# One activation table set for exponential and logarithm, and a first norm whose roots are multiplied in behind the transpose

### Which function is being tuned?

```python
def rmsnorm(x, g):                                   # x: (1, 256, 1024)
    y = x * lax.rsqrt(jnp.mean(x * x, axis=-1, keepdims=True) + RMS_EPS)
    return y * g

def hybrid_layer(x, rel_bias, g_pre, ...):           # first block
    h = rmsnorm(x, g_pre)
    proj = h @ w_in                                  # 1024 -> 6144
    ...
    log_f = jax.nn.log_sigmoid(f_pre)                # gates of the mLSTM, 4 heads

def stick_breaking_attention(q, k, v):               # second block, 8 heads of 64
    for blk in range(seq_len // Q_BLOCK):
        z = jnp.einsum("bhqd,bhkd->bhqk", qb, kb) * scale
        causal = s_idx[None, :] < t_idx[:, None]
        log_beta = jax.nn.log_sigmoid(z)
        log_1m = jnp.where(causal, jax.nn.log_sigmoid(-z), 0.0)
        suffix = lax.cumsum(log_1m, axis=3, reverse=True) - log_1m
        a = jnp.where(causal, jnp.exp(log_beta + suffix), 0.0)
        outs.append(jnp.einsum("bhqk,bhkd->bhqd", a, vb))
```

### What does the change do?

Two calls put a table set by hand that holds exponential and logarithm both: ahead of the gates, and in the mixer ahead of the first exponential.

At the head, the identity is loaded by ScalarE's queue as its first load. TensorE turns the raw token tiles as they land, and the first group of vectors between the two tiles. VectorE makes a diagonal matrix of each tile's reciprocal roots, a matmul of ones with it spreads the roots over all partitions, ScalarE copies them out of PSUM (`row_rstd`), and VectorE alone takes the eight turned blocks out, multiplying by gain and root at once. Before, VectorE and ScalarE took four blocks each. The first projection waits for the blocks two by two (`fresh="pre"`) and no longer for all of them.

```diff
--- before.py
+++ after.py
@@ -418,6 +418,8 @@
 
         relrep = U(6, HEADS1, 512)
         relw = logit[:, 0:2, :].rearrange("p a (b n) -> p (a b) n", n=P)
+        row_diag = nrm[:, 0, 0:2 * P].rearrange("p (a b) -> p a b", a=2)
+        row_rstd = nrm[:, 0, 2 * P:2 * P + S]
         mix1 = U(2, 16, S)
         relbias = U(6, HEADS1, 384)
         qT, kT, vt = U(12, 8, S), U(0, 8, S), U(10, NT, D)
@@ -506,7 +508,6 @@
                 sp.dma_start(xres[:, t, :], A["x"].rearrange("a (t p) d -> p (a t) d", p=P)[:, t, :]).then_inc(c.sem(f"x_in{t}"), 16)
             for dst, src in vload[0][1]:
                 sp.dma_start(dst, src).then_inc(c.sem("vrows_in0"), 16)
-            sp.dma_start(consts[:, 0:2 * P], A["consts"][:, 0:2 * P]).then_inc(c.sem("ident_in"), 16)
             base = [None]
 
             def piece(key, *loads):
@@ -836,11 +837,22 @@
                 done(nc.tensor.transpose(ps[b][:, 0:r], vrows[g][0:r, :], ident[0:r, 0:r]), "vec", g)
 
             pe.wait_ge(c.sem("ident_in"), 16)
-            columns_of(0)
-
-
-            turn_x("pre")
-            turned("pre")
+            banks = [J.fill(pe, "pre", q) for q in range(KC // 2)]
+            for t in range(NT):
+                pe.wait_ge(c.sem(f"x_in{t}"), 16)
+                for k in range(KC):
+                    last = nc.tensor.transpose(ps[banks[k // 2]][:, k % 2 * S + t * P:k % 2 * S + (t + 1) * P],
+                                               xres[:, t, k * P:(k + 1) * P], ident)
+                    if t == NT - 1 and k % 2:
+                        done(last, "pre", k // 2)
+                if t == 0:
+                    pe.wait_ge(c.sem("vrows_in0"), 16 * len(vload[0][1]))
+                    nc.tensor.transpose(acc[1][:, 0:vload[0][0]], vrows[0][0:vload[0][0], :], ident[0:vload[0][0], 0:vload[0][0]])\
+                        .then_inc(c.sig("first_rows_turned").sem, 1)
+            for t in range(NT):
+                pe.wait_ge(*c.at("row_diag", t))
+                last = mm(acc[0][:, t * P:(t + 1) * P], ones, row_diag[:, t, :], start=True, stop=True)
+            last.then_inc(c.sig("rows_spread").sem, 1)
 
             def ada_columns(*places):
 
@@ -858,7 +870,7 @@
                     b = J.fill(pe, "ada", ADA[x])
                     done(mm(ps[b][:, :], ones, adasum[x % 4], start=True, stop=True), "ada", ADA[x])
 
-            cols_T("b1p", "w_in", 4096)
+            cols_T("b1p", "w_in", 4096, fresh="pre")
             cols_T("b1p", "w_in", 4608)
             for g in range(1, 4):
                 columns_of(g)
@@ -1591,6 +1603,7 @@
             f = nc.scalar.activation
 
 
+            act.dma_start(consts[:, 0:2 * P], A["consts"][:, 0:2 * P]).then_inc(c.sem("ident_in"), 16)
             act.dma_start(relb[0:32, :], A["rel_bias"]).then_inc(c.sem("rel_in"), 16)
             act.wait_ge(*c.at("exponent"))
             do(f(st[:, 62:63], st[:, 63:64], ACT.Sqrt))
@@ -1640,13 +1653,9 @@
             def columns_of(g):
                 copy(vcol[:, g, 0:vload[g][0]], ("vec", g), vload[g][0])
 
-            act.wait_ge(*J.emptied("vec", 0))
-            for q in (1, 3):
-                act.wait_ge(*J.full("pre", q))
-                for j in range(2):
-                    k = 2 * q + j
-                    do(f(hT[:, k, :], ps[J.bank("pre", q)][:, j * S:(j + 1) * S], ACT.Copy, scale=vec("g_pre", k)),
-                       J.free("pre", q) if j else None)
+            act.wait_ge(*c.at("rows_spread"))
+            do(f(row_rstd, acc[0][:, 0:S], ACT.Copy), c.sig("rows_taken"))
+            act.wait_ge(*c.at("first_columns"))
             do(f(ccol[:, :], vcol[:, vat["c_2"][0], vat["c_2"][1]:vat["c_2"][1] + KC], ACT.Silu), c.sig("c_act"))
 
             for q in range(16, 20):
@@ -1672,6 +1681,7 @@
                 act.dma_start(lamv[:, i, :], everywhere(A[name], H64)).then_inc(c.sem("small_in"), 16)
             act.dma_start(rw[:, :, :], A["sw_router_3"][0].rearrange("(k p) n -> p k n", p=P)).then_inc(c.sem("rw_in"), 16)
 
+            act.preload_act_table_set("natural_log_exp_and_others")
             act.wait_ge(*c.at("gates_in"))
             do(f(lg[:, :, 0:4], gl[:, :, 4:8], ACT.Abs))
             do(f(lg[:, :, 4:8], lg[:, :, 0:4], ACT.Exp, scale=-1.0))
@@ -2291,10 +2302,19 @@
             dve.wait_ge(c.sem("x_in0"), 16)
             do(v.tensor_tensor_reduce(junk[:, :], xres[:, 0, :], xres[:, 0, :], 1.0, 0.0, ALU.mult, ALU.add, st[:, 0:1]), c.sig("squares_v", "pre"))
             dve.wait_ge(c.sem("x_in1"), 16)
+            dve.wait_ge(*c.at("first_rows_turned"))
+            do(v.tensor_copy(vcol[:, 0, 0:vload[0][0]], acc[1][:, 0:vload[0][0]]), c.sig("first_columns"))
+            dve.wait_ge(c.sem("ident_in"), 16)
             for t in range(NT):
-                invert("pre", t)
-                for h in range(2):
-                    scale_x("pre", t, h)
+                r = invert("pre", t)
+                do(v.tensor_scalar(row_diag[:, t, :], ident, r, None, ALU.mult), c.sig("row_diag", t))
+            dve.wait_ge(*c.at("rows_taken"))
+            for q in range(KC // 2):
+                b = bank("pre", q)
+                for j in range(2):
+                    k = 2 * q + j
+                    do(v.scalar_tensor_tensor(hT[:, k, :], b[:, j * S:(j + 1) * S], vec("g_pre", k), row_rstd, ALU.mult, ALU.mult),
+                       J.free("pre", q) if j else None)
             def ada_sum(*places):
 
                 for x in places:
@@ -2326,8 +2346,6 @@
                         o = 8 * {0: 0, 1: 1, 3: 2, 4: 3}[part] + 4 * half
                         do(v.tensor_tensor(modc[:, o:o + 4], b[:, 0:4], vcol[:, ga, ra + 4 * g:ra + 4 * g + 4], ALU.add), J.free("ada", g))
 
-            do(v.tensor_copy(vcol[:, 0, 0:vload[0][0]], bank("vec", 0)[:, 0:vload[0][0]]), J.free("vec", 0))
-            gains("pre", lambda k: vec("g_pre", k), every=2)
 
             def conv(ks):
```

### Where does the old version spend its time?

One profiled execution on the slowest core, in us unless ns is written; L12 is line 12 of the kernel. 1 busy time (PEld: TensorE's weight loads), 2 busy tenths in 40 slices (PEclk: granted clock), 3 DMA queues, 4 the chain that ended last, 5 costly groups with the idle time before them and its releaser, 6 DMA issues.

```text
span 2156.9 us, 30232 instructions
## 1 busy us (share of the span) xinstructions
PE 2087.5 (97%) x10504; PEld 1704.7 (79%) x10504; DVE 1565.1 (73%) x2095; ACT 1249.5 (58%) x1624; POOL 17.8 (1%) x31
## 2 busy tenths in 40 slices
PE   7999998899999999999898999999999999999999
PEld 5787657759998768998656888888888888888887
DVE  6256535686664765554358989899898989989898
ACT  2311226644444364443246888788787878878786
POOL 0000000000000000001000000000000000000000
PEclk9999999999999999999999999999999999999999
DMA  9567644236562315554315999999999999999995
GB/s 311 169 239 258 237 175 150 94 101 213 178 199 95 114 59 200 191 181 123 117 59 197 369 347 364 377 325 384 325 377 341 362 361 347 382 322 385 337 362 217
DMA packets 272063, 536.14 MB, mean 249 GB/s; under 512 B 29157, under 2 KB 80878, under 8 KB 271726
## 3 DMA queue, kind: packets, MB, share of 16 engines
q1 hardware_dynamic: 266061, 527.54, 68.6%
q10 hardware_dynamic: 5072, 4.36, 0.7%
q0 software_dynamic: 848, 3.15, 0.4%
HBM read 531.87 MB, written 3.14 MB: 248 GB/s over the span
## 4 chain that ended last, share of the span: by engine, by line
PE 90%; DVE 6%; ACT 2%; issue 1%; SPq 1%; DMA 0%; ACTq 0%; DVEq 0%
PE sum L1523 12%; PE bank L1505 9%; PE bank L1507 9%; PE bank L1506 9%; PE bank L719 9%; PE sum L1164 6%; PE sum L781 6%; PE bank L1181 3%; PE bank L1183 3%; PE bank L1182 3%; PE bank L1457 2%; PE bank L735 1%; PE sum L1271 1%; PE bank L1491 1%; PE sum L1473 1%
## 5 line engine op out<-in xcount | busy, mean ns | idle before, releaser
L2915 DVE TENSOR_TENSOR x_lo<-ring,x_hi 128x1024 fp32r<-128x1024 f32 x672 | 783.2, 1221 | 51.1 <-ACT x_hi L2065 27.5
L2065 ACT ACTIVATE x_hi<-ring 128x1024 fp32r<-128x1024 f32 x648 | 672.7, 1060 | 138.7 <-PE bank L1507 86.4
L1505 PE MATMUL bank<-x_hi,hg_hi 128*128 128x512 f32 x896 | 354.6, 396 | 1.2 <-DVE xtr L2873 1.2
L1507 PE MATMUL bank<-x_hi,hg_lo 128*128 128x512 f32 x896 | 349.9, 390 | 0.0
L1506 PE MATMUL bank<-x_lo,hg_hi 128*128 128x512 f32 x896 | 349.1, 390 | 0.0
L2272 DVE TENSOR_TENSOR w_lo<-ring,w_hi 128x1024 fp32r<-128x1024 f32 x130 | 158.1, 1225 | 114.7 <-ACT w_hi L1875 112.9
L719 PE MATMUL bank<-hT,ring 128*128 128x256 f32 x1024 | 229.2, 385 | 2.5 <-DVE hT L2159 2.5
L719 PEld LDWEIGHTS bank<-hT,ring 128*128 128x128 f32 x1024 | 197.5, 194 | 34.5 <-issue 7.5
L1875 ACT ACTIVATE w_hi<-ring 128x1024 fp32r<-128x1024 f32 x130 | 136.9, 1060 | 147.6 <-PE bank L1183 76.4
L1507 PEld LDWEIGHTS bank<-x_hi,hg_lo 128*128 128x128 f32 x896 | 168.2, 188 | 35.7
L1505 PEld LDWEIGHTS bank<-x_hi,hg_hi 128*128 128x128 f32 x896 | 168.4, 188 | 35.0 <-DVE xtr L2873 1.4
(11 more groups left out here) (481 smaller groups left out, 2844.3 us busy)
## 6 DMA issues: line engine op xcount, KB each, us to landing
ring<-in_sw_we_gate SPq DMA_DIRECT2D x114, 1024.0 KB, 7.1
ring<-in_sw_we_up SPq DMA_DIRECT2D x112, 1024.0 KB, 7.0
ring<-in_sw_we_down SPq DMA_DIRECT2D x112, 1024.0 KB, 7.1
ring<-in_w_in SPq DMA_DIRECT2D x36, 1024.0 KB, 7.5
ring<-in_w_ff SPq DMA_DIRECT2D x32, 1024.0 KB, 5.3
ring<-in_ada_w SPq DMA_DIRECT2D x24, 1024.0 KB, 7.2
ring<-in_w_out SPq DMA_DIRECT2D x12, 1024.0 KB, 7.4
ring<-in_cv_w_gate SPq DMA_DIRECT2D x11, 1024.0 KB, 5.1
```

The source lines that it names most:

```text
L1505: mm(ps[b][:, :], hg_hi[:, k, :], hi[:, cols], start=(k == 0), stop=False)
L1507: last = mm(ps[b][:, :], hg_lo[:, k, :], hi[:, cols], start=False, stop=(k == KC - 1))
L2065: go(f(x_hi[:, hp % MSLOTS, :], ring[:, s, lo:lo + PIECE // 2], ACT.Copy), c.sig("hi_ready", hp))
L2915: v.tensor_tensor(x_lo[:, hp % MSLOTS, :], ring[:, s, lo:lo + PIECE // 2], x_hi[:, hp % MSLOTS, :].bitcast(F32), ALU.subtract).then_inc(c. ...
```

### How fast was the old version?

| | before |
|---|---|
| time, median of 3 runs | 2159.07 us (2158.25 to 2160.91) |
| the profiled execution | 2158.68 us, span 2156.9 us |
| busy share: TensorE, VectorE, ScalarE | 97%, 73%, 58% |
| chain that ended last, by engine | PE 90%, DVE 6%, ACT 2%, issue 1%, SPq 1% |
| first projection matmul starts | 15.40 us |
| granted TensorE clock, 36 to 45, 49 to 58, 74 to 101 us | 1.00, 0.50, 1.00 |
| granted TensorE clock, 360 to 378, 378 to 403, 403 to 432 us | 1.00, 0.93, 0.94 |
| TensorE busy in 360 to 378, 378 to 403, 403 to 432 us | 14.39, 24.56, 22.98 us |

### What happened to the run time?

New time over old: 0.9974, so close to no change.

The changed kernel took 2154.69 us (median of 20 runs, 2150.46 to 2158.05), the kernel before 2159.48 us beside it (20 runs, 2155.87 to 2164.79). The ratio is 0.9974, 95% interval 0.9967 to 0.9981: faster by about 5.6 us (4.1 to 7.1). The profiled execution of the changed kernel took 2151.35 us, span 2149.5 us. It is one of the shorter ones, so the 7.4 us by which its span lies under that of before are more than the change is worth.

What follows compares the result with a forecast made beforehand. The prediction took TensorE, busy 97% of the span, as the bound, so only its waits could pay. From 2159.1 us it took 5.0 for the mixer and 0.4 for the head, giving 2153.7 us, range 2148.5 to 2158.3.

Steps and rivals of the forecast that it cites:

- The largest term: Mixer, TensorE's wait for the last pair of heads: three loads in its chain, together 3.8 us, enough to remove the 3.5 us.
- Eight loads leave ScalarE: Mixer: one set for exponential and logarithm removes eight loads, 10.3 us of ScalarE; beyond about 5 us, beside busy TensorE.
- The first wait gives back the one load in its chain: Mixer, TensorE's 3.8 us wait for the first pair of heads: one load in its chain, 1.3 us back.
- Some tenths: Mixer: some tenths of smaller waits, which with the first and last waits make about 5 us given back.
- keeps only the earlier constants: Head: first projection starts about 3 us earlier, but TensorE then waits longer behind the constants; only their earlier issue, 0.4 us, kept.
- The strongest way to the other side: Head: longer wait prolongs the half-clock stretch around 49 us, costing some 4.5 us; mixer gives only 1.3; about 2162 us; slower 0.07.
- The common table set ahead of the first block's gates gives nothing: Gates: one load lost and one moved earlier, but TensorE has a projection to run meanwhile, so no gain.

### Why the time fell as forecast, and where the forecast's steps were right and wrong

**Main cause.** The table loads that went out of the mixer shorten TensorE's waits there. With the common table set put into the mixer of the kernel before, and nothing else changed, it was 3.9 us faster (ratio 0.9982, 0.9971 to 0.9993), of the 5.6 us of the whole change (0.9974, 0.9967 to 0.9981). With that one call taken out of the changed kernel the gain was gone (1.0001, 0.9992 to 1.0010). TensorE's first wait fell from 3.8 to 2.7 us, and two small waits of 0.24 and 0.79 us went away, together 2.1 us. Mean time multiplied by mean granted clock, an estimate of the time at full clock, gives the mixer alone 2.3 us, the head alone 0.8 to 1.3 and the whole change 3.5 (2133.2 to 2129.7), each to about half a us. The rest of the 5.6 us cannot be divided: against the runs of the kernel before from which the 2133.2 comes, the changed kernel's mean is 4.2 us shorter, of which 0.7 is clock; in the runs beside the changed kernel itself, before was another 1.6 us longer, and their clock is not on record.

**The total and its direction were right, and the number in part by luck:** the forecast was 2153.7 us, 5.4 us less; 2154.69 us was measured, 5.6 us less by the ratio. The largest term, 3.5 us for the last wait in the mixer, did not come; smaller waits and the clock, which were not in the sum at their size, stood in for it.

**Eight loads leave ScalarE, 10.3 us, and most of it lies beside a busy TensorE: right.** The profile after has one load left in the mixer, and with 10.3 us gone from ScalarE, 4.3 us came back there, clock included. (The lead, by which the same instruction starts earlier in the changed kernel's profile, grew from 1.29 us ahead of the mixer's first wait to 5.56 behind its last.) The Trainium skill, "ScalarE: Activation LUTs", section "Rules for kernel authors", says that a kernel which needs exponential and logarithm together should take the set that holds both and pay one load; the trace agrees, one load of 1.28 us where nine stood.

**The first wait gives back the one load in its chain, 1.3 us: right.** It gave 1.1 us, in the wait and in the lead (1.29 to 2.43).

**The last wait of 3.5 us would go, because three loads lie in its chain: wrong, and the largest step of the sum.** It stayed, at 3.9 us, and at 3.5 us with the table set in the mixer alone. The step took the chain of exponential and logarithm for all that releases TensorE. What binds without the loads is the order of work. ScalarE and VectorE split each weight piece into a high and a low part for TensorE, and do the steps of the stick-breaking heads in between. VectorE has the four steps that TensorE waits for behind the low part of the next weight piece, that one waits for ScalarE's high part, and this waits for a slot which TensorE frees only when it has used up an earlier piece (at 402.74 us in the changed kernel). From there the high part, the low part and the four steps take 6.6 us up to 409.38, whenever ScalarE has finished the functions; TensorE has work for 2.8 us of them, and waits the other 3.9. When the third pair's exponential and those four steps were put one piece earlier, with no load added or removed, the wait vanished and the kernel took 2148.66 us, 10.6 us under the kernel before. The trace of before held both chains, ending together: ScalarE's logarithm ended at 408.61 us and the high part began at 408.65, while TensorE was halfway through the two pieces that it ran from 405.39 to 411.41 us, so its slot came free at about 408.4 us (an estimate, half of that stretch). Taking the loads away left the second chain to release TensorE at the same distance: with the mixer's set alone ScalarE stood idle 2.01 us in front of the high part instead of 0.04, and TensorE's wait stayed at 3.53 us. The step from 3.5 to 3.9 us has nothing to do with loads: the wait is 3.53 us in three profiles of kernels with the old head and 3.88 in four with the new one, with the loads and without, as VectorE starts the low part 0.35 us later there; why was not tried.

**"Some tenths" for smaller waits: too little.** The waits of 0.24 and 0.79 us and the restarts behind them came to 1.9 us (the lead grew from 4.05 to 5.91 us between the first wait and the last).

**The clock: not in the sum.** In the profile of before, TensorE's granted clock was 0.83 in the ten microseconds from 375 to 385 us, behind the 3.8 us wait; in the profile after it was 1.00, and the lead grew by another 1.6 us there. This is what made up for the last wait in the profiled execution. It is no fixed part of the gain: behind the shorter first wait of 2.7 us the clock stayed up in three of four kernels, and with the table set in the mixer alone it fell to 0.66.

**The head (the first norm and what feeds it) keeps only the earlier constants, 0.4 us: at first twice that, but not shown to be kept.** The large constants landed 0.70 us earlier and the work behind them started 0.86 us earlier; TensorE arrived there earlier and waited longer, 1.2 us instead of 0.9, as forecast. In the profile after, this lead was gone at 77 us, where TensorE waited 0.9 us for rows brought back by a DMA; that DMA took 17.4 to 20.3 us from issue to landing in eight profiles. At full clock the kernel with the head alone keeps 0.8 to 1.3 us by the estimate above, and none of it in measured time. The first projection did start 2.8 us earlier, behind a wait of 1.8 us for the weights. But its first nine matmuls stood 0.43 us apart and those behind them 0.22, as all of them do in the profile of before; that took back 1.9 us. It looks like the lower level of TensorE's clock, of which the trace has no record before 16.46 us, and it is not VectorE's pace: in the kernel with the third pair's steps put earlier, fifteen matmuls stood 0.43 us apart up to 18.65 us, although VectorE had written the last block by 15.40. With the mixer's set and the old head it was the first eight.

**The strongest way to the other side, that the half-clock stretch at the head with its ten matmuls of 8.88 us grows longer: it did not come, but a kin of it did.** The ten matmuls took 8.89 us. With the head changed alone, however, the kernel was slower by 4.1 and 4.5 us in two sets of runs (ratios 1.0019, 1.0009 to 1.0028, and 1.0021, 1.0010 to 1.0031), at a mean granted clock of 0.986 instead of 0.988. The one profile of such an execution loses 3.3 us in the router at 1153 to 1170 us, where the clock was 0.83 and 0.76 in two stretches that stand at 1.00 in the kernel before, with nearly the same waits. Why the clock is lower with the new head alone stays open. The Trainium skill, "TensorE: Matmul & The Clock Gate", section "What's actually happening", has the clock gated by how busy the array has been of late; the trace agrees in that each of these falls lies beside waits of TensorE, and shows that much the same waits do it in one execution and not in another.

**The common table set ahead of the first block's gates gives nothing: missed in measured time, and the reason stays open.** With this set on top of the head's change the kernel took 2158.4 us instead of 2163.0 beside the same runs of the kernel before, 4.7 us less. At full clock the estimate leaves 0.8 to 1.4 us, and no wait of TensorE that would explain it was found; most of the rest is a higher granted clock (0.9873 instead of 0.9860). The set at the gates without the new head was not tried.

### What carries over to other kernels?

A table load that is taken out pays only as far as TensorE waits for that engine; before a wait is booked as gain, follow its releaser back through the order of each engine's program to the instruction that had to stand, for it may be TensorE's own slot. Here, where two engines split the next weight piece and compute side work in one program, it paid to put the side work that TensorE needs soon ahead of the split that needs TensorE. Below half a per cent the parts of a change need not add up: the head alone was 0.2% slower, the mixer alone 0.2% faster, and both with the gates 0.26% faster, so look at the granted clock of every execution, not only of the profiled one.

### What was not expected of the hardware?

Executions of one and the same kernel differed by their granted clock: of the changed kernel's 20, those at 0.990 or above took 2150.5 to 2153.4 us, those at 0.987 to 0.989 took 2154.2 to 2158.1 us. With only the first 15 us or so of the program changed, the clock fell at 1153 us in one of two profiles; that the change did this is not shown. A profile is one of these executions, and the difference of two profiles (7.4 us here) can be larger than that of the kernels (5.6 us).
